# The second layer's key/value modulation weights loaded ahead of the first experts and multiplied in the first routing

**Profiler page.** How to read it: one execution, slowest core, us unless ns; L and a number is a source line. 1 busy time by engine, 2 the same in 40 slices (tenths; PEclk the granted TensorE clock), 3 DMA queues, 4 the chain that set the end, 5 groups by cost and what they waited for, 6 DMA issues and landing times.

```text
span 841.2 us, 11315 instructions
## 1 busy us (share of the span) xinstructions
PE 776.1 (92%) x3800; PEld 373.3 (44%) x3800; DVE 375.2 (45%) x964; ACT 130.4 (15%) x355; POOL 77.1 (9%) x153
## 2 busy tenths in 40 slices
PE   6899999999999998997949999999899999898994
PEld 3584576445333332332316746764443333233331
DVE  2176876546622221222045967764654222221225
ACT  1102144102200000000002103550230000001000
POOL 2000000012200010000004000020311001000000
PEclk9999999999999998998979999999999999999998
DMA  8999996196899999999999899820669999999991
GB/s 347 429 423 428 429 425 240 48 411 242 319 425 428 425 425 430 424 425 428 426 427 423 334 430 417 368 100 23 277 238 428 425 428 422 431 423 427 427 399 59
DMA packets 23412, 304.62 MB, mean 362 GB/s; under 512 B 2720, under 2 KB 3232, under 8 KB 5280
## 3 DMA queue, kind: packets, MB, share of 16 engines
q1 hardware_dynamic: 22752, 303.14, 86.1%
q10 hardware_dynamic: 576, 0.40, 0.1%
HBM read 302.49 MB, written 1.05 MB: 361 GB/s over the span
## 4 chain that ended last, share of the span: by engine, by line
PE 77%; DMA 13%; DVE 6%; ACT 2%; issue 1%; POOL 1%; DVEq 0%; SPq 0%; ACTq 0%
PE ps L1844 14%; PE ps L1675 7%; DMA ring<-in_ada_w_dram 7%; PE ps L1852 7%; PE ps L1659 7%; PE ps L1646 7%; DMA ring<-in_moe_w_up_dram 6%; PE ps L1759 6%; PE ps L1866 6%; PE ps L1857 5%; PE ps L1876 3%; PE ps L1550 2%; PE ps L1827 2%; PE ps L1883 1%; PE ps L1950 1%
## 5 line engine op out<-in xcount | busy, mean ns | idle before, releaser
L1844 PE MATMUL ps<-ring,hT 128*64 128x512 f32 x288 | 129.4, 603 | 5.5 <-DMA spare<-in_moe_w_up_dram 4.7
L1845 PE MATMUL ps<-ring,hT 128*64 128x512 f32 x224 | 99.3, 595 | 0.0
L1348 DVE TENSOR_TENSOR arena<-arena,ps 128x256 f32<-128x256 f32 (+1 forms) x32 | 11.9, 371 | 175.6 <-ACT arena L858 95.7
L432 DVE SCALAR_TENSOR_TENSOR spare<-ring,csig,spare 128x512 f32<-128x512 f32 x112 | 86.2, 769 | 3.8
L1844 PEld LDWEIGHTS ps<-ring,hT 128*64 128x64 f32 x288 | 38.8, 139 | 87.5 <-issue 87.5
L1857 PE MATMUL ps<-arena 128*128 128x512 f32 x144 | 66.6, 605 | 3.2 <-DVE arena L1357 3.2
L1852 PE MATMUL ps<-ring,arena 128*64 128x512 f32 x128 | 58.4, 598 | 0.2 <-DVE arena L1350 0.2
L1853 PE MATMUL ps<-ring,arena 128*64 128x512 f32 x128 | 58.4, 598 | 0.0
L1646 PE MATMUL ps<-hT,ring 128*128 128x256 f32 x256 | 55.7, 379 | 1.5 <-ACT hT L730 1.5
L1659 PE MATMUL ps<-ring,hT 128*128 128x512 f32 x128 | 55.9, 595 | 0.0
L1646 PEld LDWEIGHTS ps<-hT,ring 128*128 128x128 f32 x256 | 48.5, 190 | 8.1 <-ACT hT L730 1.6
(11 more groups left out here) (312 smaller groups left out, 1062.9 us busy)
## 6 DMA issues: line engine op xcount, KB each, us to landing
ring<-in_moe_w_gate_dram SPq DMA_DIRECT2D x26, 2048.0 KB, 19.8
ring<-in_moe_w_up_dram SPq DMA_DIRECT2D x26, 2048.0 KB, 16.5
ring<-in_ada_w_dram SPq DMA_DIRECT2D x24, 2048.0 KB, 15.8
ring<-in_moe_w_down_dram SPq DMA_DIRECT2D x24, 2048.0 KB, 20.1
ring<-in_fox_w_in_dram SPq DMA_DIRECT2D x6, 2048.0 KB, 21.7
spare<-in_moe_w_up_dram SPq DMA_DIRECT2D x6, 2048.0 KB, 21.9
stream<-in_moe_w_gate_dram SPq DMA_DIRECT2D x6, 2048.0 KB, 24.4
ring<-in_kv_ada_w_dram SPq DMA_DIRECT2D x4, 2048.0 KB, 17.3
```

The source lines that it names most:

```text
L432: ins = alu.scalar_tensor_tensor(out=dst, in0=w[:, k, :], scalar=csig[:, k:k + 1], in1=dst, op0=ALU.mult, op1=ALU.add)
L1844: t.matmul(ps[0:CAP, bank, :], lhs(k), wcols(ng)[:, k, :], start=(k == 0), stop=(k == KC - 1))
L1845: mm = t.matmul(ps[CAP:P, bank, :], lhs(k), wcols(nu)[:, k, :], start=(k == 0), stop=(k == KC - 1))
```

**Starting point.**

| what | value |
|---|---|
| median of 3 runs | 847.03 us (846.75 to 847.07) |
| profiled execution, its own time | 842.93 us |
| its span in the profile | 841.2 us |
| TensorE busy | 776.1 us (92%) |
| VectorE busy | 375.2 us (45%) |
| ScalarE busy | 130.4 us (15%) |
| GpSimd busy | 77.1 us (9%) |
| read from memory | 302.49 MB, 361 GB/s over the span |
| transfer rate in the 40 slices of the first experts' later part | 424 to 430 GB/s |
| chain that ended last | TensorE 77%, DMA 13%, VectorE 6% |

**Reference program.**

```python
def ada_params(c, w, b):
    return jax.nn.silu(c) @ w + b          # w: 1024 x 2048 for each group of the kernel

def modulate(x, shift, scale):
    return x * (1.0 + scale[:, None, :]) + shift[:, None, :]

for l in range(2):
    mod = ada_params(c, ada_w[l], ada_b[l])
    sh_a, sc_a, g_a, sh_f, sc_f, g_f = jnp.split(mod, 6, axis=-1)
    if l == 0:
        h = modulate(x, sh_a, sc_a)
        ...                                 # forgetting attention -> y
    else:
        kv_sh, kv_sc = jnp.split(ada_params(c, kv_ada_w, kv_ada_b), 2, axis=-1)
        hk = modulate(x, kv_sh, kv_sc)
        kv = hk @ kv_w                      # shared keys and values
        ...                                 # differential attention -> y
    x = post_norm_residual(x, y, g_a, ln_attn_g[l], ln_attn_b[l])
    h = modulate(x, sh_f, sc_f)
    m = grouped_moe(h, router_w, router_b, moe_w_gate[l], moe_w_up[l], moe_w_down[l])
    x = post_norm_residual(x, m, g_f, ln_ffn_g[l], ln_ffn_b[l])
```

**Modification.** Group 4 is moved ahead of the pieces of the first experts in the list. Its product is made in the first routing (`route(0)`), in two halves, where some matmuls on unused banks (`zeroed`) stood before, and ScalarE copies its row out in front of the first experts. In its old place stand short matmuls whose results nobody reads (`idle_work`). The product of group 3, which was spread in four parts over the end of the first attention, is made in one go at the last step of the attention loop, and parts of the output projection take the places of the other three. The weights of the output projection are scaled on VectorE in another order. Parts of the residual's matmuls in the first layer are moved to an earlier place.

```diff
--- before.py
+++ after.py
@@ -89,8 +89,8 @@
     cols(N_Q[0], fox_w_in, 0, 1)
     ada(3, 0, 1, 2, 3)
     cols(N_WO[0], fox_w_o, 0, 0, 1)
+    ada(4, 0, 1, 2, 3)
     experts_pieces()
-    ada(4, 0, 1, 2, 3)
     cols(N_K[1], kv_w, 0, 0, 1)
     ada(5, 0, 1)
     cols(N_V[1], kv_w, 1024, 0)
@@ -752,8 +752,6 @@
                 norm = M_NORM[m]
                 act.wait_ge(cols_r, m + 2)
                 for b in range(NB):
-                    if m == 2 and b:
-                        mod_row_out(4)
                     for k in range((KC, 4)[b]):
                         if k % 4 == 0:
                             act.wait_ge(ht_mm, 4 * norm + 2 * b + k // 4 + 1)
@@ -882,6 +880,7 @@
             mod_row_out(3)
             turned(1)
             router_exp(0)
+            mod_row_out(4)
             experts(0)
 
             turned(2)
@@ -1460,11 +1459,8 @@
                     share(2, 3, range(4 * p, 4 * p + 4))
                 if p >= 3:
                     pair_out(p - 3)
-                if p in (5, 6):
-                    gate_weights(0, 0, p - 5)
-                if p == PAIRS_H:
-                    gate_weights(0, 1, 0)
-                    gate_weights(0, 1, 1)
+                if 5 <= p <= PAIRS_H:
+                    gate_weights(0, (p - 5) % 2, (p - 5) // 2)
             nothing_added()
             mod_cols(2, 4)
             gate_row(1, 5)
@@ -1608,17 +1604,18 @@
 
             def turn_stream(norm):
                 if norm == 1:
-                    mod_product(4, range(0, 5))
+                    idle_work(5, 7)
                 for b in range(NB):
                     if b and norm == 1:
-                        mod_product(4, range(5, KC))
+                        idle_work(3, 7)
                     elif b:
                         residual_bias(norm // 2, 0)
-                        zeroed((2,))
+                        if norm:
+                            zeroed((2,))
+                        else:
+                            residual_rows(0, 0, (0,))
                     for s_ in range(2):
                         pe.wait_ge(xn_r, 4 * norm + 2 * b + s_ + 1)
-                        if norm == 1 and b and s_:
-                            pe.wait_ge(mod_row, 4)
                         for k in range(4 * s_, 4 * s_ + 4):
                             mm = t.transpose(turned_bank(b, k), h[:, b, k * P:(k + 1) * P], ident[:, :])
                         mm.then_inc(ht_mm, 1)
@@ -1775,7 +1772,10 @@
                 m = (1, 4)[l]
                 pe.wait_ge(ht_ready[0], HT_ACT[m] - 4)
                 block_logits(0)
-                zeroed((4,))
+                if l:
+                    zeroed((4,))
+                else:
+                    residual_rows(0, 0, (1,))
                 stream_turned(m)
                 block_logits(1)
                 for b in range(NB):
@@ -1783,8 +1783,11 @@
                     mm = t.matmul(ps[:, 5, b * NE:(b + 1) * NE], lT[:, b * P:(b + 1) * P], ssum[:, :], start=True, stop=True)
                 mm.then_inc(rt_mm, 1)
                 residual_bias(l, 1)
-                residual_rows(l, 0)
-                zeroed((4, 6))
+                if l:
+                    residual_rows(l, 0)
+                    zeroed((4, 6))
+                else:
+                    mod_product(4, range(0, 4))
                 pe.wait_ge(rt_mask, l + 1)
                 both = rt[:, 6, :]
                 at = 64
@@ -1792,6 +1795,8 @@
                 t.matmul(ps[:, 5, at + NB * NE:at + 2 * NB * NE], ones[:, :], both, start=True, stop=True).then_inc(rt_mm, 1)
                 pe.wait_ge(tot_r, l + 1)
                 residual_rows(l, 1)
+                if l == 0:
+                    mod_product(4, range(4, KC))
 
             def block_logits(b):
                 for kk in range(2):
@@ -1810,10 +1815,10 @@
                 if b == 1:
                     mm.then_inc(res_mm, 1)
 
-            def residual_rows(l, b):
+            def residual_rows(l, b, halves=(0, 1)):
 
                 pe.wait_ge(x_ready, 2 * NB * l + b + 1)
-                for q in range(2):
+                for q in halves:
                     t.matmul(ps[:, 2 * b + q, :], identa[:, :], xres[:, b, q * 512:q * 512 + 512],
                              start=False, stop=True, skip_group_check=True)
 
@@ -1828,6 +1833,8 @@
                                         pick[:, b, 0:S], start=True, stop=True)
                     pe.wait_ge(picked, NB * l + 1)
                     for k in range(4):
+                        if k == 3 and l == 0:
+                            pe.wait_ge(mod_row, 4)
                         part_(k, 0)
                     pe.wait_ge(picked, NB * l + 2)
                     for k in range(KC):
@@ -2016,7 +2023,7 @@
                     query_unit(0, p + 1, hT)
                 if p == PAIRS_H - 1:
                     pe.wait_ge(q_ev, PAIRS_H)
-                    mod_product(3, range(0, 2))
+                    mod_product(3)
                 if p >= 2:
                     for T in (2 * p - 4, 2 * p - 3):
                         turn_probs(T, T % 4, 2 * (T + 1))
@@ -2027,23 +2034,21 @@
                     fox_values(p - 3)
             pe.wait_ge(o_ev, 4)
             scored(PAIRS_H - 2)
-            out_weights(0, 2)
+            out_weights(0, 1)
             out_part(0, 0, 0, range(0, 4))
             for T in (HF - 4, HF - 3):
                 turn_probs(T, T % 4, 2 * (T + 1))
             fox_values(PAIRS_H - 3)
-            mod_product(3, range(2, 4))
+            out_weights(0, 2)
+            out_part(0, 0, 1, range(0, 4))
             for T in (HF - 2, HF - 1):
                 turn_probs(T, T % 4, 2 * (T + 1))
             fox_values(PAIRS_H - 2)
             scored(PAIRS_H - 1)
             out_part(0, 1, 0, range(0, 4))
-            mod_product(3, range(4, 6))
             fox_values(PAIRS_H - 1)
-            mod_product(3, range(6, KC))
+            out_part(0, 1, 1, range(0, 4))
             out_weights(0, 4)
-            for b in range(NB):
-                out_part(0, b, 1, range(0, 4))
             pe.wait_ge(o_ev, PAIRS_H)
             turn_mod(2, 4)
             spread_gate(1, 5)
```

**Predicted.** The prediction took the weight stream to bound the kernel at the first experts. Key projection at 433.3 + 20.7 + 4 = 458, less 3.5 gain, against 451.7: about 2.8 us slower; forecast 849.3 us, range 843 to 853.

**Outcome.** New time over old: 1.0026, so close to no change.

The changed kernel takes 848.30 us in the median of 9 runs (847.63 to 849.14), against 846.04 us of the kernel before (845.54 to 848.31, 9 runs): a ratio of 1.0026, 95% interval 1.0015 to 1.0036, so 2.3 us slower. The profiled execution has a span of 846.0 us. The two spans, 841.2 and 846.0, differ by more than the medians, because the profiled execution of before was already 2.1 us ahead where the change begins: the product of group 3 (the modulation of the first experts' input), which stands behind work that both kernels do in the same order, starts at 142.69 us before and at 144.78 after.

What follows compares the result with a forecast made beforehand.

Steps and rivals of the forecast that it cites:

- the weight stream: At the first experts: the in-order loading of weight pieces, 2.1 MB and 4.9 us each, claimed to bound the kernel there.
- a ring full again: After the first attention: three moved pieces and one expert piece flow from about 150 us, filling all slots at about 171.
- The delay of the expert pieces: In the first experts: every expert piece stands four places later, so it lands about 20.7 us later, less the stream's gain.
- The gain of the stream: In the gap before the first experts: slots freed sooner let the stream gain 3 to 4 us; break-even at 6.
- the idle time: In the gap before the first experts: idle stretches of about 5, 14 and 11 us replace some 34 us.
- The path from the last normalization to the key projection: Behind the first experts: turning the stream and starting the projection take about 4 us after the last normalization.
- the sum of 2.8 us: At the start of the key projection: 458 - 3.5 - 451.7, about 2.8 us slower.
- The end of the new product: In the first routing: the product of group 4 ends near 206 us and only then frees four slots.
- The way to the other side: Slots free sooner or the experts' tail runs tighter; the stream gains some 11 us, giving 842 us; chance of faster 0.27.

**Why the prediction was right.**

**What sets the end of the first experts.** The prediction said that the weight stream does: pieces of 2 MB, loaded in order into a few slots, each as soon as its slot comes free. It counted the cost at the start of the key projection, the first work behind the first experts. Shown: with the product of the moved group (group 4, the modulation of the shared keys and values) made ten microseconds sooner, and short matmuls on unused banks put back in its place, its slots came free 9.99 us sooner, the key projection started 9.95 us sooner, and the kernel took 837.4 us, although the gather in front of the experts came 3.75 us later. With 3.4 us of idle matmuls put ahead of the gather alone, the key projection came 0.45 us later, and the kernel took 849.05 us, 2.5 us over the kernel before, where the change alone is 2.3 over it. So TensorE's path ahead of the experts is not what costs; the release of the slots is.

**The main cause of the measured 2.3 us.** The moved pieces delay every expert piece behind them by almost their full length, and this costs a little more than their old place did. All terms are from the two traces, counted from the product of group 3 (the modulation of the first experts' input), which starts both. Every expert piece stands four places later in an in-order stream: that is 19.6 us, the time that the four pieces took in the kernel before (from 417.3 to 436.89 us). The last normalization of the experts' output came 17.83 us later, so the stream made up only 1.8 of them. Against this the old place of the four pieces is saved, which cost 15.46 us behind the last normalization (18.39 to 2.93 us): above all a wait of 3.7 us for the fourth piece and then their product, which ran in part at the lower clock. The remainder is 2.37 us of loss. The change moved 19.6 us of transfers into an empty stretch of some 17 us, and yet nearly all of that emptiness only moved on: in the 73 us from the start of that stretch 17.1 MB flowed before and 18.0 MB after.

**Why the gap could not be filled.** The prediction counted slots: 7.1 to 7.4 us for the product of group 3 made in one go, a ring full again at about 171 us, two slots from the output projection, and four only when the product of group 4 ends in the routing. The trace has 7.00 us for the product and the rest in this order: issues stop at 153.7, go on at 186.05 and 189.48 with one piece each, and at 209.05 with four. With the product of group 3 made in one go but group 4 left in its old place, the kernel took 846.43 us against 846.53: the stream started 14.6 us sooner, into slots that nobody emptied before the experts began.

**Sizes.** The mechanism held, and three of the sum's sizes missed. The delay of the expert pieces was put at 20.7 us and is 19.6. The prediction took it from the landing of the last moved piece, and so counted in a bias vector of 0.5 MB, about 1.2 us at 427 GB/s, that stood between the expert pieces and the moved ones and landed at 417.3; it stays behind the expert pieces in both kernels. The gain of the stream was given as 3 to 4 us and was 1.8, or 2.1 by the bytes, about half: the idle time was taken to fall from some 34 to 30 us, and by the bytes at 425 GB/s it fell from 32.8 to 30.7 of the 73 us. The path from the last normalization to the key projection was given as about 4 us and took 2.93. The misses of 1.1, 1.7 and 1.1 us have different signs and nearly cancel, so it is partly luck that the sum of 2.8 us is so close to the 2.4 of the trace and the 2.3 of the times. The forecast time of 849.3 us is also not that sum, which gives 849.8 on the 847.03 us known then. The end of the new product was put near 206 us and was 209.05, of which 2.1 are the later start of this execution.

**The way to the other side.** The prediction named one: slots that come free sooner, a stream that gains some 11 us, and 842 us. The change didn't do it, but the mechanism is real: with the whole product of group 4 made earlier, between the turns of the two blocks in front of the first routing, the stream gained about 12 us over the kernel before (22.3 against 17.1 MB in the same 73 us, at 425 GB/s), and the kernel took 837.4 us, 1.0% under it.

Where the stream ran without a break, both kernels had one rate: from 223 to 302 us the changed kernel moved 427 GB/s, and from 221 to 300 us the kernel before 425. So what the stream could gain in these runs was idle time filled, and not a faster rate. The Trainium skill, "DMA: Bandwidth & Descriptors", section Bandwidth, has 425 GB/s for a 16 MB transfer on a core that streams alone. The trace agrees.

**What to carry to other kernels.**

In these runs an empty stretch of the transfer queue was worth filling only as far as what was put there also left its buffer in time: count, for each stretch, which buffers come free and when, and not how many microseconds of transfer would fit. A load moved ahead of a long in-order stream delays all of that stream by its own length (here 19.6 us), and the delay is only paid back by idle time that truly vanishes (here 1.8 us); compare it with what the load cost in its old place (here 15.46 us), part of which was hidden behind other work. Where a product stands between a buffer and its next load, choose its place by when it frees the buffer, as long as the work behind it waits for the loads anyway: here 10 us sooner was worth 10 us, with a compute path that was 3.75 us longer at that point.

**What the runs showed of the hardware.**

In both kernels the granted clock of TensorE fell to its lower level while TensorE waited for a transfer. In the changed kernel TensorE had nothing to do from 411.8 until the piece that landed at 416.37 us, and the windows around it show the clock at 0.50 behind the wait and 1.00 again after (the number before the last two is the clock):

```profile
408.00:416.00 8.00, 3.83 (x26) 0.91 (x22) 4.24 (x10) 0.00 (x0) 0.00 (x0) 0.95 1.01 427
416.00:422.00 6.00, 5.38 (x14) 1.91 (x16) 0.00 (x0) 0.00 (x0) 0.00 (x0) 0.50 1.00 423
422.00:430.00 8.00, 7.27 (x45) 2.35 (x45) 0.00 (x0) 0.87 (x2) 0.00 (x0) 1.00 1.01 430
```

The steps of a gate and up product took 0.81 us each there in the chain of waits (417.75, 418.60, ...) and 0.41 us from 422.52 on. These are the two levels, 1.2 and 2.4 GHz, that the Trainium skill has in "TensorE: Matmul & The Clock Gate", Part 1. Here the slow steps cost next to nothing: TensorE came to the last up piece at 426.40, and that piece had landed only at 426.1, so faster steps would have waited for it.

In the kernel before, the lower level did cost time. TensorE waited from about 427 us for the fourth of the moved pieces, and the windows show the clock in the wait and in the product behind it:

```profile
432.00:436.00 4.00, 0.00 (x0) 0.00 (x0) 1.31 (x2) 0.00 (x0) 0.00 (x0) 0.53 1.01 430
436.00:440.00 4.00, 2.98 (x16) 0.91 (x20) 0.00 (x0) 0.00 (x0) 0.00 (x0) 0.50 1.00 426
440.00:444.00 4.00, 4.00 (x28) 0.94 (x20) 0.00 (x0) 0.00 (x0) 0.00 (x0) 0.69 1.00 417
```

The first 40 of the 64 matmul records that the trace has of this product took 7.20 us there. In the changed kernel all 64 records of the product of group 3 took 7.00 us, at a clock of 1.00. By that rate 40 would take 4.4, so about 2.8 us of what the old place cost were the low clock; this is an estimate, as no run changed the clock alone.
